# Dropping the 16 meta tokens behind the input projection, and narrower column blocks in pass one

**Profiler page.** One profiled execution on the slowest core, in us unless ns is written; L12 is line 12 of the kernel. 1 busy time (PEld: TensorE's weight loads), 2 busy tenths in 40 slices (PEclk: granted clock), 3 DMA queues, 4 the chain that ended last, 5 costly groups with the idle time before them and its releaser, 6 DMA issues.

```text
span 900.3 us, 14626 instructions; the slowest of 8 cores (896.6 to 900.3 us)
## 1 busy us (share of the span) xinstructions
PE 875.6 (97%) x4893; PEld 448.2 (50%) x4893; DVE 431.7 (48%) x715; ACT 262.1 (29%) x519; POOL 132.9 (15%) x249
## 2 busy tenths in 40 slices
PE   5999899999999999999999999999999999999996
PEld 2444566654664566456644444444444444444442
DVE  4576656656435322433267665665651422231246
ACT  4564433223322122012236524332231011101123
POOL 5545212002100000100022001120110000000011
PEclk9999999999999999999999999999999999999999
DMA  8973753539809714843794993363762834352503
GB/s 199 221 143 61 102 108 55 89 94 195 139 25 177 175 29 90 161 97 65 112 207 135 216 200 71 59 104 45 129 112 51 146 77 84 54 96 48 94 38 150
DMA packets 56524, 100.24 MB, mean 111 GB/s; under 512 B 40562, under 2 KB 41202, under 8 KB 49284
## 3 DMA queue, kind: packets, MB, share of 16 engines
q0 software_dynamic: 10768, 66.75, 42.5%
q1 hardware_dynamic: 45540, 32.37, 14.2%
q10 hardware_dynamic: 144, 0.20, 0.1%
HBM read 139.36 MB, written 11.53 MB: 168 GB/s over the span
## 4 chain that ended last, share of the span: by engine, by line
PE 93%; DMA 3%; issue 1%; ACT 1%; DVE 1%; POOL 1%; DVEq 0%; ACTq 0%; POOLq 0%
PE ps L695 59%; PE ps L703 30%; DMA xres<-xp 1%; DMA ring<-w_f 1%; PE ps L854 1%; DMA xres<-xm 1%; PE ps L784 0%; PE ps L844 0%; PE ps L855 0%; PE ps L821 0%; PE ps L773 0%; PE ps L937 0%; PE ps L809 0%; DVE xres L1188 0%; PE ps L724 0%
## 5 line engine op out<-in xcount | busy, mean ns | idle before, releaser
L695 PE MATMUL ps<-hT,ring 128*128 128x368 bf16 (+2 forms) x2720 | 506.9, 343 | 1.9 <-DMA ring<-w_f 1.1
L695 PEld LDWEIGHTS ps<-hT,ring 128*128 128x128 bf16 x2720 | 260.9, 98 | 229.1 <-issue 5.9
L703 PE MATMUL ps<-ring,R 128*128 128x512 bf16 (+2 forms) x1028 | 222.5, 377 | 0.0
L1394 DVE TENSOR_TENSOR R<-ps,sgt 128x368 bf16<-128x368 f32 (+1 forms) x110 | 66.1, 601 | 236.7 <-PE ps L695 229.1
L703 PEld LDWEIGHTS ps<-ring,R 128*128 128x128 bf16 (+1 forms) x1028 | 101.3, 99 | 118.3 <-issue 1.2
L1116 ACT ACTIVATE sgt<-ps 128x368 f32<-128x368 f32 (+1 forms) x110 | 57.6, 524 | 316.4 <-PE ps L695 316.4
L1403 DVE TENSOR_TENSOR xres<-xres,ps 128x512 f32<-128x512 f32 (+2 forms) x103 | 69.7, 680 | 66.7 <-PE ps L703 66.5
L1085 ACT ACTIVATE sgt<-ps 128x368 f32<-128x368 f32 (+1 forms) x80 | 41.9, 524 | 105.5 <-PE ps L695 72.9
L695 PE MATMUL ps<-R,ring 128*128 128x368 bf16 (+1 forms) x320 | 70.6, 343 | 0.6 <-ACT R L1046 0.6
L948 ACT ACTIVATE R<-xres 128x1024 bf16<-128x1024 f32 (+1 forms) x42 | 44.4, 1056 | 81.3 <-DVE xres L1358 43.3
L1455 POOL DMA_DIRECT2D ring<-w_f x34 | 18.6, 549 | 294.2 <-PE ps L695 195.7
(11 more groups left out here) (137 smaller groups left out, 494.3 us busy)
## 6 DMA issues: line engine op xcount, KB each, us to landing
ring<-w_f POOLq DMA_DIRECT2D x30, 1024.0 KB, 11.7
ring<-w_a POOLq DMA_DIRECT2D x23, 1024.0 KB, 11.2
y_p<-xres SPq DMA_DIRECT2D x15, 512.0 KB, 2.9
xres<-xp POOLq DMA_DIRECT2D x8, 512.0 KB, 12.1
R<-xp SPq DMA_DIRECT2D x8, 512.0 KB, 6.8
xres<-xp SPq DMA_DIRECT2D x8, 512.0 KB, 29.5
ring<-w_f POOLq DMA_DIRECT2D x4, 768.0 KB, 12.2
R<-sgla SPq DMA_DIRECT2D x2, 1024.0 KB, 11.6
```

Of the source, the lines that this page charges most:

```text
L695: ins = e.matmul(out, lhsT=wk(k), rhs=src[:, k, c0:c0 + n], start=(k == 0), stop=(k == K - 1))
L703: ins = e.matmul(out, lhsT=src[:, k, c0:c0 + r], rhs=rk(k), start=(k == 0), stop=(k == K - 1))
L1394: e.tensor_tensor(out=actb[:, f, c0:c0 + n], in0=ps('fu', *key)[:, 0:n], in1=sgt[si][:, 0:n], op=ALU.mult).then_inc(*up('act', 'act', *key))
```

**Timings so far.**

| | before |
|---|---|
| time, median of 3 runs (range) | 902.86 us (902.78 to 903.69) |
| the profiled execution: its time, its span | 902.03 us, 900.3 us |
| spans of the 8 cores | 896.6 to 900.3 us |
| busy: TensorE, VectorE, ScalarE, GpSimd | 875.6, 431.7, 262.1, 132.9 us |
| share of the last-ending chain: TensorE, DMA | 93%, 3% |
| DMA moved, mean rate | 100.24 MB, 111 GB/s |

**Computes.**

```python
xp = concat([meta_tokens, x_prompt])            # 16 + 2048 rows per core
xs = x_sample                                   # 16 sequences x 4 rows = 64 rows per core
for x in (xp, xs):
    h = RMSNorm(x)                              # width 1024
    u, q, k, v, og, zr, ga, gb = split(h @ w_in)
    y_a = pool_mix(u) @ w_pool_proj             # trailing windows 2, 4, 8, 16
    o   = gated_linear_attention(q, k, v, decay(zr))   # chunks, state carried on
    y_b = (RMSNorm_per_head(o) * silu(og)) @ w_gla_proj
    x = x + (sigmoid(ga) * y_a + sigmoid(gb) * y_b) @ w_out
    gate, up = split(RMSNorm(x) @ w_ffn_in)     # 2 x 2816
    x = x + (silu(gate) * up) @ w_ffn_out
y_prompt = RMSNorm(xp[16:]);  y_sample = RMSNorm(xs)
# also returned: the last 15 rows of u and the attention states
```

**Modification.** Behind the input projection of `u`, `k`, `v` and the decay the sample unit has 64 rows in place of 80: output gate, query, scores, output, both projections, residual, second norm and feed-forward net of the meta rows are left out. X, Y and Z become 364, 364 and 360 columns, so their starts move to 364 and 728. The buffers `actb`, `merged`, `pooled` and `ofT` have rows of 1088 columns (`MG`) in place of 1104; `hT`, `keT` and `qeZ` keep 1104. The pooled mixer's window over the meta rows and its eight small VectorE operations go. The remaining hunks replace `ucol` by `mcol`, or `SR` by `NS`, in the same way.

```diff
--- before.py
+++ after.py
@@ -21,6 +21,7 @@
 PT = 1024
 MC = PT + SR
 SC = PT
+MG = PT + NS
 FF_GROUPS = [(0, 6), (6, 8), (14, 8)]
 NRING = 4
 NX = 3
...
@@ -31,15 +32,14 @@
 C_SEG = 336
 C_D0 = 354
 C_D0S = 866
-C_RC = 946
-C_GN = 1010
-C_GK = 1138
-C_BG = 1266
-C_PS = 1268
-C_NB = 1272
-NCS = 1274
-
-BLK = {'S': (SC, SR), 'A': (0, 512), 'B': (512, 512), 'X': (0, 368), 'Y': (368, 368), 'Z': (736, 368)}
+C_GN = 946
+C_GK = 1074
+C_BG = 1202
+C_PS = 1204
+C_NB = 1208
+NCS = 1210
+
+BLK = {'S': (SC, SR), 'T': (SC, NS), 'A': (0, 512), 'B': (512, 512), 'X': (0, 364), 'Y': (364, 364), 'Z': (728, 360)}
 UNITS = {0: ['S', 0, 1, 2, 3, 4, 5, 6, 7], 1: [0, 1, 2, 3, 4, 5, 6, 7]}
 COLS = {0: ['X', 'Y', 'Z'], 1: ['A', 'B']}
 
...
@@ -48,9 +48,14 @@
     return (SC, SR, 8) if u == 'S' else (u * 128, 128, u)
 
 
+def mcol(u):
+
+    return (SC, NS, 8) if u == 'S' else (u * 128, 128, u)
+
+
 def units_in(p, blk):
     c0, n = BLK[blk]
-    return [u for u in UNITS[p] if ucol(u)[0] < c0 + n and ucol(u)[0] + ucol(u)[1] > c0]
+    return [u for u in UNITS[p] if mcol(u)[0] < c0 + n and mcol(u)[0] + mcol(u)[1] > c0]
 
 
 def blocks_of(p, u):
...
@@ -329,7 +332,7 @@
             drop(jq)
             if has_s:
                 for g in range(4):
-                    add(('pm', 0, 'S', g))
+                    add(('pm', 0, 'T', g))
                 yield 0.2
             j0 = take(p, 'a', 4)
             jp = take(p, 'a', 5)
...
@@ -602,20 +605,20 @@
     gn_bc = cs[:, C_GN:C_GN + 128]
     pscale_c = cs[:, C_PS:C_PS + 4]
     wgk_s = cs[:, C_GK:C_GK + 128]
-    actb = bfv(R1, 0, 8 * MC).rearrange("p (a n) -> p a n", a=8)
+    actb = bfv(R1, 0, 8 * MG).rearrange("p (a n) -> p a n", a=8)
     hb1 = [bfv(R1, k * 2048, 1024) for k in range(8)]
     keT = bfv(R1, 0, 2 * MC).rearrange("p (a n) -> p a n", a=2)
     wtmp = [f32v(R1, i * 2176, 544) for i in range(2)]
     cumb = [f32v(R1, 12672, 1024), f32v(R2, 12288, 1024)]
     Eb = f32v(R2, 0, 4 * 1055).rearrange("p (g n) -> p g n", g=4)
-    merged = bfv(R2, 0, 8 * MC).rearrange("p (a n) -> p a n", a=8)
+    merged = bfv(R2, 0, 8 * MG).rearrange("p (a n) -> p a n", a=8)
     xst = [f32v(R2, k * 4096, 1024) for k in range(NX)]
     keTM = bfv(R1, 12672, 8 * 256).rearrange("p (u n) -> p u n", u=8)
     prepS = [f32v(R4, 17152, 2 * SR), f32v(R1, 16768, 2 * SR)]
     prepA = [f32v(R4, 8960 + i * 4096, 1024) for i in range(2)]
     prepB = [f32v(R1, 4480 + i * 4096, 1024) for i in range(2)]
-    pooled = bfv(R4, 0, 4 * MC).rearrange("p (g n) -> p g n", g=4)
-    ofT = bfv(R4, 8960, 4 * MC).rearrange("p (h n) -> p h n", h=4)
+    pooled = bfv(R4, 0, 4 * MG).rearrange("p (g n) -> p g n", g=4)
+    ofT = bfv(R4, 8960, 4 * MG).rearrange("p (h n) -> p h n", h=4)
     junk = bfv(R4, 0, 1024)
     Sall = f32v(R4, 0, 4096)
     hb0 = [bfv(R3, 9216 + k * 2048, 1024) for k in range(4)]
...
@@ -697,7 +700,7 @@
 
         def token(key, freed, rk, src, u, K=8, n=512):
 
-            c0, r, us = ucol(u)
+            c0, r, us = ucol(u) if key[0] == 'v' else mcol(u)
             out = bank(key, freed)[0:r, 0:n]
             for k in range(K):
                 ins = e.matmul(out, lhsT=src[:, k, c0:c0 + r], rhs=rk(k), start=(k == 0), stop=(k == K - 1))
...
@@ -792,7 +795,8 @@
             elif what == 'qk':
                 p, blk, c, j = s[1:]
                 slab(j, ('qk', p, blk, c))
-                ins = feature(('qk', p, blk, c), ('qkE', p, blk, c), lambda k: w8(j)[:, k, c * 128:(c + 1) * 128], hT, blk)
+                ins = feature(('qk', p, blk, c), ('qkE', p, blk, c), lambda k: w8(j)[:, k, c * 128:(c + 1) * 128], hT,
+                              'T' if blk == 'S' and c < 2 else blk)
                 ins.then_inc(*up('qk_mm', 'qk', p, blk, c))
             elif what == 'rot':
                 rot['n'] = s[1]
...
@@ -803,8 +807,6 @@
                 if once('d_wpg'):
                     e.wait_ge(*at('d_wpg'))
                 e.wait_ge(*at('pooled', p, blk, g))
-                if blk == 'S':
-                    e.wait_ge(*at('pooled', 0, 'M', g))
                 out = bank(('pm', p, blk, g), ('pmE', p, blk, g))
                 ins = e.matmul(out[:, 0:n], lhsT=wpg_b[:, g * 128:(g + 1) * 128], rhs=pooled[:, g, c0:c0 + n], start=True, stop=True)
                 ins.then_inc(*up('pool_mm', 'pm', p, blk, g))
...
@@ -816,10 +818,11 @@
                     for c in range(4):
                         e.wait_ge(*at('qkE', p, blk, c))
                 out = bank(('sc', p, u), ('am', p, u))
-                psv = out[0:r, :].rearrange("p (h n) -> p h n", h=4)
+                n = mcol(u)[1]
+                psv = out[0:n, :].rearrange("p (h n) -> p h n", h=4)
                 for c in range(2):
-                    ins = e.matmul(psv[:, 2 * c:2 * c + 2, 0:r], lhsT=keT[:, c, c0:c0 + r],
-                                   rhs=qeZ[:, 2 * c:2 * c + 2, c0:c0 + r], start=True, stop=True)
+                    ins = e.matmul(psv[:, 2 * c:2 * c + 2, 0:n], lhsT=keT[:, c, c0:c0 + n],
+                                   rhs=qeZ[:, 2 * c:2 * c + 2, c0:c0 + n], start=True, stop=True)
                 ins.then_inc(*up('score_mm', 'sc', p, u))
                 if u in ('S', 0, 1):
                     pt = bank(('kT', p, u), ('kE', p, u))[:].bitcast(BF16)
...
@@ -860,11 +863,11 @@
                     sv = ring[j % NRING][:, :].rearrange("p (s c v) -> p s c v", s=16, c=2)
                     p1 = bank(('o', 0, 'S'), ('oTs',))
                     for h in range(4):
-                        e.matmul(p1[:, h * SR:(h + 1) * SR], lhsT=vTM[0:SR, us, h * 128:(h + 1) * 128],
-                                 rhs=attm[0][0:SR, h, 0:SR], start=(h == 0), stop=False, skip_group_check=True)
+                        e.matmul(p1[:, h * NS:(h + 1) * NS], lhsT=vTM[0:NS, us, h * 128:(h + 1) * 128],
+                                 rhs=attm[0][0:NS, h, 0:NS], start=(h == 0), stop=False, skip_group_check=True)
                     for s_ in range(16):
                         for c in range(2):
-                            o = p1[:, 2 * c * SR:(2 * c + 2) * SR].rearrange("p (e n) -> p e n", e=2)[:, :, 4 * s_:4 + 4 * s_]
+                            o = p1[:, 2 * c * NS:(2 * c + 2) * NS].rearrange("p (e n) -> p e n", e=2)[:, :, 4 * s_:4 + 4 * s_]
                             ins = e.matmul(o, lhsT=sv[:, s_, c, :], rhs=qeZ[:, 2 * c:2 * c + 2, SC + 4 * s_:SC + 4 + 4 * s_],
                                            start=False, stop=(s_ == 15 and c == 1), skip_group_check=True)
                     ins.then_inc(*up('out_mm', 'o', 0, 'S'))
...
@@ -889,7 +892,7 @@
                 oc = half * 4 + c
                 slab(j, ('g2',) + key)
                 if kind == 'a':
-                    for b in {'X': ['A'], 'Y': ['A', 'B'], 'Z': ['B', 'S'], 'A': ['A'], 'B': ['B']}[blk]:
+                    for b in {'X': ['A'], 'Y': ['A', 'B'], 'Z': ['B', 'T'], 'A': ['A'], 'B': ['B']}[blk]:
                         if once('pmE', p, b):
                             e.wait_ge(*at('pmE', p, b, 3))
                 else:
...
@@ -1172,15 +1174,8 @@
             o = 16 - w
             c0 = BLK[blk][0]
             e.wait_ge(*at('sum', p, blk, g, g))
-            e.scalar_tensor_tensor(out=pooled[:, g, c0:c0 + 512], in0=ws[:, o + m:o + m + 512], scalar=1.0 / w,
-                                   in1=E[:, 15 + m:527 + m], op0=ALU.mult, op1=ALU.subtract).then_inc(*up('pooled', 'pooled', p, blk, g))
-            if m:
-                mt = ws[:, o:o + 16]
-                e.wait_ge(*at('pooled', p, blk, g))
-                e.tensor_tensor(out=mt, in0=mt, in1=cs[:, C_RC + 16 * g:C_RC + 16 * g + 16], op=ALU.mult).then_inc(*up('sums', 'mt', g))
-                e.wait_ge(*at('mt', g))
-                e.tensor_tensor(out=pooled[:, g, SC + NS:SC + SR], in0=mt, in1=E[:, 15:31],
-                                op=ALU.subtract).then_inc(*up('pooled', 'pooled', 0, 'M', g))
+            e.scalar_tensor_tensor(out=pooled[:, g, c0:c0 + 512], in0=ws[:, o:o + 512], scalar=1.0 / w,
+                                   in1=E[:, 15:527], op0=ALU.mult, op1=ALU.subtract).then_inc(*up('pooled', 'pooled', p, blk, g))
             yield
 
         def scaled(x, dst, g_bc, r, us, *key):
...
@@ -1268,7 +1265,7 @@
                 if j < 2:
                     for h in range(2):
                         pr = slice(h * 64, h * 64 + 64)
-                        e.scalar_tensor_tensor(out=qeZ[pr, 2 * c + h, c0:c0 + n], in0=pq[pr, 0:n], scalar=DK ** -0.5, in1=eT[pr, c, :],
+                        e.scalar_tensor_tensor(out=qeZ[pr, 2 * c + h, c0:c0 + n], in0=pq[pr, 0:n], scalar=DK ** -0.5, in1=eT[pr, c, 0:n],
                                                op0=ALU.mult, op1=ALU.mult).then_inc(*up('qk_out', 'qkE', p, blk, j))
                 else:
                     if j == 2:
...
@@ -1386,7 +1383,7 @@
                 p, gi, f, blk = key
                 c0, n = BLK[blk]
                 if gi == 0:
-                    b0, b1 = (f * MC + c0) * 2, (f * MC + c0 + n) * 2 - 1
```

(32 more changed lines are left out.)

**Effect.** About level: a run takes 0.16% less time than it did.

The changed kernel took 901.55 us (median of 20 runs) beside 902.85 us for the kernel before (median of 20 runs on the same chip). The ratio is 0.9984 with a 95% interval of 0.9978 to 0.999: 0.9 to 2.0 us faster, where 3.8 us had been forecast. Some executions fell into a slower state, with a lower granted clock on one die or both; the ratios and all mean times and mean spans leave them out, the medians do not. The profiled execution took 902.21 us with a span of 900.3 us, which is the same span as before; the cores ran from 896.3 to 900.3 us (896.6 to 900.3 us before). The bulk of the forecast gain is missing, and one profiled span against another shows nothing of it.

What follows compares the result with a forecast made beforehand. TensorE was taken to set the pace where the change acts. Block columns (3.6 us) and small sample unit products (0.2 us) gave 902.86 - 3.8 = 899.1 us, between 898.0 and 901.3 us.

Steps and rivals of the forecast that it cites:

- The price of a column: Block matmuls on TensorE: 0.417 ns per column and about 2.5 ns fixed, a slope over 144 columns.
- step of 8 or 16 columns: Widths charged in steps: of 8, only Z gains 1.8 us, 901.0 us; of 16, nothing, 902.8 us; no separate chance.
- block starts at byte 728 and 1456: Starts of Y and Z might cost 1088 matmuls 5% each: 8.5 us more, about 907.6 us; any slowdown over 0.2%: 0.06.
- both ways to another time: Widths charged in steps (901.0 or 902.8 us), or new block starts costing 8.5 us (about 907.6 us).
- the 3.6 us of the forecast: `feature` products behind the input projection: 8704 columns go at 0.417 ns each, 3.6 us.
- Token products of the sample unit give nothing: Sample unit's `token` products still stream 512 weight columns, whatever the rows are, so they give nothing.
- The rest stays: Across the kernel, counts of matmuls, weight loads and bytes of weights stay; weights should still arrive ahead.
- The 0.2 us of small products: Queries, pooled mixes, scores and outputs of the sample unit lose some 450 columns, 0.2 us.
- the few tenths of VectorE: Eight small window operations leave VectorE where TensorE idled only 3 us: at most a few tenths.

**Why the prediction was too high.**

**What it said:** 16 of 1104 token columns leave every product that streams a block of token columns, 3.6 us; some smaller products of the sample unit give 0.2 us; the rest stays. Sum 3.8 us, 899.1 us. Measured: 901.55 us, 1.3 us less than before.

**The main cause.** The forecast gain is real, and two costs that the change brings with it gave most of it back. One is the change between 128 and 64 loaded weight columns whenever TensorE comes to the sample unit, 1.55 us; the other is new waits for VectorE from a shifted order of steps, 1.2 us. With both taken out (sample unit's weights loaded 80 columns wide, attention steps in their old order) the kernel took 897.83 us beside 902.47 us before, 4.6 us less (3.8 to 5.9). With the wide weights alone it took 899.18 us, with the old order alone 900.06 us.

**The price of a column: right.** It had been worked out as 0.417 ns a column and 2.5 ns fixed, from matmuls of 368 and 512 columns. In the changed kernel the starts lie 154.2 ns apart at 364 columns and 152.5 ns at 360, where 368 took 155.9 ns; 364 x 0.417 + 2.5 is 154.3 and 360 x 0.417 + 2.5 is 152.6. The Trainium skill's page "TensorE: Matmul & The Clock Gate", section "Wait — 56ns, not 53.3ns?", has the start-to-start time as the columns over 2.4 GHz and about 2.5 ns; the trace agrees. There is no step of 8 or 16 columns, and block starts at byte 728 and 1456 cost nothing, so both ways to another time that the prediction named were not taken. In the kernel with both costs out the 1632 block matmuls sum to 251.9 us for 255.5 us, the 3.6 us of the forecast.

**"Token products of the sample unit give nothing": the step that failed.** These are the products of output gate, output projection and down projection in which the unit's rows are the loaded weights. They still stream 512 columns, but with 64 weight columns in place of 80 they hold TensorE up when it comes to them and when it leaves: going in takes 117 ns more than the 216 ns from start to start that hold otherwise, coming out 106 ns. Seven visits in pass one make 1.55 us. The same narrow loads put into the kernel before, with nothing else, took it from 902.47 to 903.89 us (ratio 1.0005 to 1.0025), and loading 80 columns again restored 216 ns throughout. The page "TensorEngine Tiling (Array Packing)" of the Trainium skill, section "Key Properties", says that changing the tiling mode, not just the tile, drains TensorE. That fits, though the kernel asks for no tiling by name: the 80-wide loads pass without a bubble among the 128-wide ones and the 64-wide ones do not. That the tiling mode is the reason was not shown. Which width between 64 and 80 is the border was not measured.

The entry's price could be read before the change. The kernel before has such narrow loads in its attention state products, and core 4 shows one behind four block matmuls (start us, busy us, what):

```profile
95.83 0.79 PE L695 MATMUL ps<-R,ring 128*128 128x368 bf16 x4
96.54 0.30 PE L844 MATMUL ps<-R 128*64 128x128 bf16 x4
```

The first narrow matmul starts 0.71 us behind the first of the four. Three distances are 156 ns, so the fourth is about 250 ns, 94 ns over the rule. Behind a matmul of 512 columns the first narrow one starts 309 ns later in place of 216 ns, as at the new visits.

**"The rest stays": the second step that failed.** The prediction took the order of the work as given. The plan places attention steps by a cost that counts columns, so narrower blocks moved 17 of them one product later, and TensorE waited for VectorE's gate merges 1.11 us at 107 us (0.82 before), 0.42 us at 153 us and 0.56 us at 160 us, where it had not waited at all before. With the old order and the same narrow blocks one wait of 0.78 us was left. So the share of busy time (VectorE at 63% from 120 to 230 us) was a poor guide: VectorE has room on average, but not at every step.

**The 0.2 us of small products and the few tenths of VectorE: mis-sized.** By start distances the sample unit's query products gave 0.2 us. But its scores, attention product, key transposes and output transposes, most of which now have 64 weight columns or 64 rows among wide ones, rose by 0.34 us together: the first score product and the first output transpose, too, start 309 to 310 ns behind the 512-column matmul before them in place of 216 ns. TensorE's wait at the sample unit's pooled product, where VectorE lost eight operations, shrank only from 1.56 to 1.47 us.

**The ledger** of one quiet core, one with no wait for weights: -3.6 for the blocks, +1.55 for the visits, +1.2 for the waits, +0.15 for the small products, together -0.7 us. The same terms can be held against the mean span of the eight cores, averaged over the runs, less that of the kernel before (898.4 us):

| kernel | ledger, us | mean span, us |
|---|---|---|
| changed kernel | -0.7 | -0.4 (from another set of runs) |
| with 80 weight columns again | -2.3 | -2.2 |
| with the old order | -2.0 | -1.8 |
| with both | -3.6 | -3.6 |
| kernel before with 64 weight columns | +1.55 | +1.5 |

The measured time says somewhat more: 0.9 to 2.0 us less for the changed kernel, and with both costs out 4.5 us less in the mean. It is the time of the slowest core. Of those 4.5 us, the span of the slowest core holds 4.1 us (900.3 to 896.2), and 0.4 us lie outside the span. Why the slowest core gained more than the mean one is not settled; with both out there are only six runs.

**What to carry to other kernels.**

Before rows are cut from a stationary operand, look at the width of its neighbours: a short product with 64 weight columns among 128-wide ones cost 0.22 us a visit here, whatever it saved, and a few unused columns more (80) cost nothing. Look in the trace of the kernel before for a product that already has the new shape, and read the distance of its start from the one before. When a schedule is computed from sizes, compare the step lists of the two kernels before pricing a change of size; it may carry a reordering that nobody wrote. When a sound sum fails, put the side effects back one at a time: here the mean span lay 2.2 us under the kernel before with the wide loads back, 1.8 us with the old order, and 3.6 us with both, and each difference was within 0.3 us of what the traces had priced.

**What the runs showed of the hardware.**

- A single matmul's distance is linear down to steps of 4 columns: 155.9, 154.2 and 152.5 ns for 368, 364 and 360.
- A change between 128 and 64 loaded weight columns costs 117 ns in and 106 ns out, at the full granted clock and with no other engine waited for. A profile's idle column shows nothing of it (0.0 beside the 128*64 group); only start distances or the length of a chain piece do.
- The first matmul with 32 weight columns, or with 64 rows in place of 128, also starts 309 ns behind a 512-column one in place of 216 ns (the decay's products in the kernel before); 80 weight columns do not.
- What makes a core the slowest is partly a wait for weights (`ring<-w_f`) near 675 us, in pass two, where no column changed. In the profiled run with both costs out, core 0 had one of 1.1 us and a span of 896.0 us, core 6 none and 893.4 us. The other part is the start: in the kernel before, core 3 (900.3 us) came to the same gate wait at 108.1 us and core 4 (896.6 us) at 105.9 us, and core 3 waited 1.1 us for weights besides.
